# Reordering the ScalarE and VectorE work at the start of a SwiGLU stage, and one load at the start of the kernel

**Profiler page.** The page is one execution under the profiler, slowest core; times in us unless marked ns, Lnnn a source line. Parts: engine busy times, 40 slices in busy tenths (PEclk is TensorE's granted clock), DMA queues, the critical chain, the costliest instruction groups (busy, mean ns, idle before and its releaser), DMA issues.

```text
span 3059.3 us, 62511 instructions
## 1 busy us (share of the span) xinstructions
PE 2949.1 (96%) x26858; PEld 2520.1 (82%) x26858; DVE 1617.2 (53%) x2012; ACT 999.0 (33%) x1690; POOL 1433.4 (47%) x991
## 2 busy tenths in 40 slices
PE   8999999989988889999999999999999999999998
PEld 7888888788887878998788888887898788888887
DVE  6332643266665653234966664555232876665452
ACT  4122211234433442233433331222232533333222
POOL 4555454334543444426644442445625655443344
PEclk9999999989989999999999999999999999999999
DMA  4433454321122212111223326454111123335642
GB/s 167 166 101 113 157 163 156 121 62 43 44 57 68 57 55 95 45 43 42 97 111 138 138 111 261 179 200 158 42 42 55 69 110 124 138 124 216 232 155 85
DMA packets 176011, 347.23 MB, mean 113 GB/s; under 512 B 47232, under 2 KB 104576, under 8 KB 170112
## 3 DMA queue, kind: packets, MB, share of 16 engines
q1 hardware_dynamic: 175744, 343.35, 32.4%
HBM read 240.53 MB, written 102.76 MB: 112 GB/s over the span
## 4 chain that ended last, share of the span: by engine, by line
PE 71%; DVE 6%; issue 3%; DMA 1%; ACT 1%; POOL 0%; SPq 0%; DVEq 0%; ACTq 0%
PE ps L2168 28%; PE ps L1617 21%; PE ps L2120 6%; PE ps L1723 2%; PE ps L1887 2%; PE ps L1889 2%; PE ps L1871 2%; PE ps L1841 1%; DVE tu L2447 1%; DMA w_raw<-in_weights 1%; PE ps L1968 1%; PE ps L1772 1%; PE ps L1827 1%; PE ps L1795 1%; PE ps L1816 1%
## 5 line engine op out<-in xcount | busy, mean ns | idle before, releaser
L796 POOL TENSOR_TENSOR w_lo<-w_raw,w_hi 128x512 fp32r<-128x512 f32 x256 | 381.6, 1514 | 517.9 <-ACT w_hi L1082 514.6
L1617 PE MATMUL ps<-a_hi,w_hi 128*128 128x512 f32 x1140 | 446.2, 391 | 15.8 <-DVE a_lo L2347 9.8
L1617 PE MATMUL ps<-a_lo,w_hi 128*128 128x512 f32 x1140 | 444.4, 390 | 0.0
L1082 ACT ACTIVATE w_hi<-w_raw 128x512 fp32r<-128x512 f32 x256 | 147.1, 623 | 671.9 <-PE ps L1617 537.5
L1617 PE MATMUL ps<-a_hi,w_lo 128*128 128x512 f32 x1140 | 351.5, 390 | 0.0
L2168 PE MATMUL ps<-a_hi,w_hi 128*128 128x512 f32 x800 | 312.1, 390 | 4.1 <-ACT p_t L1448 2.3
L2168 PE MATMUL ps<-a_hi,w_lo 128*128 128x512 f32 x800 | 311.3, 389 | 0.0
L2168 PE MATMUL ps<-a_lo,w_hi 128*128 128x512 f32 x800 | 311.2, 389 | 0.0
L1617 PEld LDWEIGHTS ps<-a_hi,w_hi 128*128 128x128 f32 x1140 | 214.6, 188 | 62.0 <-DVE a_lo L2347 9.8
L1617 PEld LDWEIGHTS ps<-a_hi,w_lo 128*128 128x128 f32 x1140 | 214.3, 188 | 44.9
L1617 PEld LDWEIGHTS ps<-a_lo,w_hi 128*128 128x128 f32 x1140 | 214.6, 188 | 44.1 <-issue 0.2
(11 more groups left out here) (366 smaller groups left out, 6645.6 us busy)
## 6 DMA issues: line engine op xcount, KB each, us to landing
w_raw<-in_weights SPq DMA_DIRECT2D x228, 512.0 KB, 4.1
hidden<-hid SPq DMA_DIRECT2D x44, 1024.0 KB, 3.8
zT<-z_out SPq DMA_DIRECT2D x44, 512.0 KB, 3.8
a_hi<-hidden SPq DMA_DIRECT2D x44, 512.0 KB, 8.2
a_lo<-hidden SPq DMA_DIRECT2D x44, 512.0 KB, 9.3
w_raw<-kvw SPq DMA_DIRECT2D x32, 512.0 KB, 3.2
suv<-zT SPq DMA_DIRECT2D x16, 512.0 KB, 4.9
x<-in_xT SPq DMA_DIRECT2D x16, 512.0 KB, 5.7
```

The costliest lines, as they stand in the source:

```text
L796: pool.tensor_tensor(low_t[:, u, part, :], w_raw[:, u, part, :], high[:, u, part, :].bitcast(F32), ALU.subtract).then_inc(S["w_lo_done"], 1)
L1082: act.activation(split_into(pair)[0][:, u, part, :], w_raw[:, u, part, :], ACT.Copy).then_inc(S["w_hi_done"], 1)
L1617: mm = pe.matmul(to[:, nb, 0:w], wt[:, u, k, :], r[:, k, nb * w:(nb + 1) * w], start=(k == 0 and r is hi_in and wt is w_hi), stop=(k == kn ...
```

**Timings so far.**

| | before |
|---|---|
| median of 3 runs | 3061.12 us (3053.07 to 3075.24) |
| the profiled execution | 3061.12 us, span 3059.3 us |
| mean granted TensorE clock | 0.983 |
| TensorE busy | 2949.1 us (96%) |
| VectorE busy | 1617.2 us (53%) |
| GpSimd busy | 1433.4 us (47%) |
| ScalarE busy | 999.0 us (33%) |

**Task.**

```python
def swiglu(h, w_gate, w_up, w_down):
    return (jax.nn.silu(h @ w_gate) * (h @ w_up)) @ w_down

z = rmsnorm(x, norm1_g[l]) @ w_in[l]
...
x = x + mem_cross_attn(rmsnorm(x, norm2_g[l]), mem, mem_norm_g[l],
                       wq_x[l], wk_x[l], wv_x[l], wo_x[l])
x = x + swiglu(rmsnorm(x, norm3_g[l]), w_gate[l], w_up[l], w_down[l])
return rmsnorm(x, norm_f_g)            # D_FF = 2816
```

**Modification.** The load of the gains is issued third instead of first. At the start of the SwiGLU stage the high and low parts of the difference block `x_dif` (`dif_high`, `dif_lo`) move behind those of `t2` and `t4`, `t3_hi` and `silu(0)` move ahead of the copies of pair 1, the low part of `t4` moves ahead of the first gate tile, and the low part of `t3` and two weight sums move behind it; the counts of the waits follow. For pair 2 the special order is dropped: `copy_5(2)` now stands behind `hidden_hi(1)`, and `hidden_raw(1)` behind `weight_sum_3(3)`, as for all later pairs. The first pairs of the down projection take the loop's order of ScalarE work too.

```diff
@@ sync
-            sp.dma_start(gain[:], gains).then_inc(S["in_first"], 16)
             load_job(0, 0, ROW_IN)
             sp.dma_start(in_raw[:, 0, :], xT[0, :, 0:TB]).then_inc(S["in_first"], 16)
+            sp.dma_start(gain[:], gains).then_inc(S["in_first"], 16)
@@ scalar
-                act.wait_ge(S["values_half"], since("values_half", HALF * hf + 1))
-                for k in range(HT):
-                    dif_high(k)
                 for j in range(HT):
                     act.wait_ge(S["t_raw"], since("t_raw", T_RAW * hf + HT + j + 1))
                     act.activation(t2_hi[:, j, :], t2_raw[:, j, :], ACT.Copy).then_inc(S["t_hi"], 1)
...
                 act.activation(t4_hi[:], t4_raw[:], ACT.Copy).then_inc(S["t_hi"], 1)
+                act.wait_ge(S["values_half"], since("values_half", HALF * hf + 2))
                 act.wait_ge(S["met_rows"], since("met_rows", hf + 1))
                 act.activation(rstd[:], ps[:, 4:6, :].rearrange("p a b -> p (a b)"), ACT.Copy).then_inc(S["t_hi"], 1)
+                for k in range(HT):
+                    dif_high(k)
+                act.activation(t3_hi[:], t3_raw[:], ACT.Copy).then_inc(S["t_hi"], 1)
                 high(1, 2)
+                silu(0)
                 copy_1(1)
                 high(1, 3)
-                act.activation(t3_hi[:], t3_raw[:], ACT.Copy).then_inc(S["t_hi"], 1)
                 copy_5(1)
                 high(1, 4)
-                silu(0)
                 q_d = q_ff + FF_TILES
                 for p in range(1, FF_TILES):
                     if p > 1:
                         copy_1(p)
                     if p > 1 and p + 1 < FF_TILES:
                         high(p + 1, 0, 6)
-                    if p == 2:
-                        copy_5(p)
                     hidden_hi(p - 1)
-                    if p > 2:
+                    if p > 1:
                         copy_5(p)
...
                 copy_1(D1)
                 copy_5(D1)
-                high(D1 + 1, *operand_order(D1 + 1)[:-1])
-                copy_1(D1 + 1)
-                high(D1 + 1, operand_order(D1 + 1)[-1])
-                copy_5(D1 + 1)
-                high(D1 + 2, *operand_order(D1 + 2))
-                for p in range(D1 + 2, D1 + PAIRS_OUT):
+                for p in range(D1, D1 + PAIRS_OUT):
                     more = p + 1 < D1 + PAIRS_OUT
-                    copy_1(p)
+                    if p > D1:
+                        copy_1(p)
                     if more:
                         high(p + 1, 0, 6)
-                    copy_5(p)
+                    if p > D1:
+                        copy_5(p)
@@ tensor
                     if p == 1:
-                        pe.wait_ge(S["t_hi"], since("t_hi", T_HI * hf + 10))
+                        pe.wait_ge(S["t_hi"], since("t_hi", T_HI * hf + 6))
...
-                    sevens(p, free if p > 1 else (S["stat_rt"], n0 + 2), (4, 5, 6, 7) if p == 1 else None)
+                    sevens(p, free if p > 1 else (S["stat_rt"], n0 + 2), (6, 6, 7, 7) if p == 1 else None)
@@ vector
-                for k in range(HT):
-                    dif_lo(k)
                 dve.wait_ge(S["stat_rt"], n0 + 2)
                 dve.reciprocal(row_rs[:], row_rt[:]).then_inc(S["rstd_done"], 1)
...
-                low_block(t2_hi, t2_lo, t2_raw, 8)
-                weight_sum_4(1)
-                weight_sum_2(1)
+                low_block(t2_hi, t2_lo, t2_raw, 4)
+                low_block(t4_hi, t4_lo, t4_raw, 5)
+                for k in range(HT):
+                    dif_lo(k)
+
                 dve.wait_ge(S["job_done"], 2 * q_ff + 1)
-                dve.wait_ge(S["t_hi"], since("t_hi", T_HI * hf + 10))
+                dve.wait_ge(S["t_hi"], since("t_hi", T_HI * hf + 6))
                 dve.tensor_tensor(gate_t[:], flat(slot(0)), rstd[:], ALU.mult).then_inc(S["job_out"], 1)
                 dve.wait_ge(S["job_out"], 2 * q_ff + 1)
                 dve.sem_inc(S["gate_s"], 1)
-                low_block(t3_hi, t3_lo, t3_raw, 11)
-                low_block(t4_hi, t4_lo, t4_raw, 9)
+                weight_sum_4(1)
                 dve.wait_ge(S["job_done"], 2 * q_ff + 2)
                 dve.tensor_tensor(up_t[:], flat(slot(1)), rstd[:], ALU.mult).then_inc(S["job_out"], 1)
+                weight_sum_2(1)
                 hidden_raw(0)
                 dve.sem_inc(S["job_done"], 2 * FS)
+                low_block(t3_hi, t3_lo, t3_raw, 11)
                 hidden_lo(0)
...
                     part(p - 1, "c21", "um")
-                    if p == 2:
-                        hidden_raw(p - 1)
+                    if more:
                         weight_sum_3(p + 1)
-                    else:
-                        if more:
-                            weight_sum_3(p + 1)
-                        hidden_raw(p - 1)
+                    hidden_raw(p - 1)
                     if more:
                         weight_sum_1(p + 1)
```

More of the change, by code:

```diff
@@ L2771, in dif_lo @@
                 def dif_lo(k):
-                    dve.wait_ge(S["t_hi"], since("t_hi", T_HI * hf + k + 1))
+                    dve.wait_ge(S["t_hi"], since("t_hi", T_HI * hf + HT + 2 + k + 1))
                     dve.scalar_tensor_tensor(a_lo[:, k, N2], x_dif[:, k, N2], scale(k), a_hi[:, k, N2].bitcast(F32),
```

**Outcome.** Run time went up by 0.97%.

The changed kernel takes 3093.34 us (median of 8 runs, 3086.76 to 3104.68) where the kernel before takes 3064.49 us beside it (8 runs, 3052.61 to 3075.24). The ratio is 1.0097, with a 95% interval of 1.0069 to 1.0126: about 30 us slower.

The account below looks back on a forecast made before the run. TensorE, busy for 96% of the span, was taken as the bound. From 3061 us, 6 us were added for pair 2's copy and 0.4 taken off for the gains' load: about 3066 us, range 3053 to 3075 us.

Parts of the forecast that it names:

- The down projection's order: First pairs of the down projection, ScalarE's order: the change there gives back about nothing.
- the change touches TensorE only where the SwiGLU stage opens: Whole kernel: TensorE, busy 96% of the span, is touched only at the SwiGLU opening, once in each half of the tokens.
- Pair 2's copy: SwiGLU stage, ScalarE: copy of pair 2's second product begins about 3 us later, all lost by TensorE; 6 us over both halves.
- The opening: SwiGLU opening: 2.4 us wait before pair 1's last product goes, but TensorE waits for the difference block instead; about zero.
- The gains' load: Load of the gains, issued third instead of first: gives back at most its issue slot of 0.40 us.
- The way to the other side: SwiGLU opening: VectorE's new order removes both waits and the clock dip; gives back about 8 us, ending near 3053 us.
- within 1% of before: Whole kernel's time: 98% chance of within 1%, 1% for faster and 1% for slower by over 1%.

**Why the prediction was wrong.**

The main cause of the measured outcome is two statements of ScalarE's program: the copies out of PSUM (`copy_5`) of the second block product of pair 2, in the SwiGLU stage, and of pair D1+1, in the down projection, were set behind work that waits for a weight load or for VectorE, and TensorE waited for them 15.5 us in all, in four places (2.3 us before), with a lower clock behind them. With these two copies alone moved back, the changed kernel took 1.0009 times the time of before (0.9989 to 1.0029) instead of 1.0097.

- **The down projection's order was put at "about nothing". This step failed, and it is about half of the loss.** The prediction held that the change touches TensorE only where the SwiGLU stage opens, and gave the down projection no row and no reading of ScalarE's order. With this order alone put into the kernel before, the time rose by 0.43% (0.20 to 0.67), some 13 us. The copy of pair D1+1 stood behind the high part of weights whose load was issued at 1988.87 us and landed at 1993.92, and began at 1995.06. TensorE had begun the last matmul that it could do at 1991.57 and then waited 3.73 us for the copy. In the kernel before, ScalarE stood 5.93 us for the same load, but with that copy done. Moving the one copy back took the down projection from 4.75 and 7.93 us over before, in the two halves, to -1.05 and +0.48.

- **Pair 2's copy was to come about 3 us late, for 6 us in both halves. The mechanism was right, the term too small.** The copy did wait for the hidden tile's high part, that for gate x up, and that for the weight sum behind GpSimd, as forecast. TensorE's wait for it grew from 0.8 to 3.8 us in the first half, the 3 us of the sum. That the size came out is partly luck: counted from the matmul at 1413.27 us (1419.60 in the changed kernel), GpSimd let the weight sum begin 0.5 us sooner, where the prediction took off 1.5 to 2 us, and the sum then took 0.69 us instead of the 1.66 us put in for it. What the term left out is the clock: in the 3.50 us behind the wait it was 0.56 on average, with 9 matmuls, where 15 took 3.00 us at full clock. Moving this copy back alone shortened the two SwiGLU stages by 3.3 and 4.3 us, in single traces. In time, restoring pair 2's order in the changed kernel on ScalarE and VectorE lowered the ratio from 1.0097 to 1.0055, 13 us, with intervals that overlap slightly; moving the copy back where that of pair D1+1 was back already lowered it from 1.0043 to 1.0009, 10 us, with intervals that overlap too. The time with this copy alone moved back did not show a gain (1.0110, 1.0066 to 1.0154, four runs). So the 6 us were 10 to 13, and this share is known less well than the sum of both copies.

- **The opening was put at about zero. This came near.** With the opening and the load alone the kernel took 1.0009 times the time of before (0.9978 to 1.0041), and its two SwiGLU stages were 1.99 and 1.65 us longer. In each half TensorE waits 4.3 us for the difference block's low part, as forecast, and no longer waits 2.4 us before pair 1's last product.

- **The gains' load was to give back at most 0.40 us.** The first matmul starts at 9.62 us instead of 9.75: 0.13 us.

- **The way to the other side, both waits gone and no dip of the clock, did not come about.** The wait of 2.4 us went, but one of 4.3 us came and that of 0.8 us grew to 3.8, and the dips became more: in the 3.50 us behind the difference block the mean clock was 0.54, behind the copy 0.56.

- **The sum and the range.** 3066 us was the sum of one term of 6 us and three near zero (the opening, the down projection and the gains' load); the time was 3093.34, over the range's end of 3075. Terms read from waits alone left out what the clock takes after a wait, and a part of the diff that was not traced through its engine's order was counted as free. In the SwiGLU stage and the down projection of both halves, TensorE's waits at the block products grew by 16.8 us and the stages by 25.2 us; with both copies moved back the stages grew by 2.15 - 1.13 + 1.95 - 0.14 = 2.8 us. That the time stayed within 1% of before, which the prediction held all but certain, is luck: it is 0.97%, with an interval up to 1.26%.

That ScalarE could not pass the load to reach a copy that was ready agrees with the Trainium skill, "PSUM — Partial Sum Buffer", section "Engine vs sequencer instructions", which says that the queues of ScalarE, VectorE and GpSimd are strictly first in, first out. The trace agrees: ScalarE idled 5.18 us ahead of the high part at 1994.00, while the product to be copied was done: at 1991.57 TensorE had already begun the last matmul of the product after it.

That the clock falls behind a wait agrees with the Trainium skill, "TensorE: Matmul & The Clock Gate", Part 1, which says that a gate sets TensorE's clock by how busy the engine was recently, to one of two levels, 1.2 or 2.4 GHz. The trace agrees: the means of 0.54 and 0.56 behind the waits lie near the lower level, and matmuls start 0.43 us apart there, against 0.23 us ahead of the wait.

**What to carry to other kernels.**

A copy that frees or feeds an accumulator should stand, in its engine's program, ahead of anything that waits for a later tile's load; making a special case at a stage's start regular can undo exactly that, since a loop's order is safe only once the loads run ahead (here TensorE waited for 4 of the 50 copies of this kind, each near the start of a stage). For every statement moved, ask which semaphore it will stand behind on its engine, and when that comes at the first trips, and price a wait of TensorE with the matmuls lost to the clock behind it (here 16.8 us of added waits went with 25.2 us). The longest wait of a stage need not be the one to mend: 4.3 us for an operand cost about 2 us in each half, since waits of 3.3 us went in exchange, while 3 us more for a copy were lost whole, and the clock behind them too.

**What was not expected of the hardware.**

The mixing stage, the same instructions in the traces of all eight kernels, took from 618.3 us (3.44 us less than before) to 636.3 us (14.48 more). The six that took longer than in the kernel before have a lower granted clock, 0.90 to 0.92. From 600 to 1260 us the kernel before has, in the busy-time table,

```profile
600.00:1260.00 660.00, 593.95 (x15375) 532.75 (x15374) 375.18 (x686) 252.79 (x513) 293.76 (x226) 0.94 0.21 58
```

and the kernel with the down projection's order alone

```profile
600.00:1260.00 660.00, 598.26 (x15253) 535.22 (x15252) 373.41 (x683) 250.80 (x508) 289.16 (x225) 0.90 0.21 57
```

The clock alone does not rank them: the changed kernel, also at 0.90, took 6.12 us more than before, and the kernel with both copies moved back 13.48 us more at 0.92. A stretch that nobody changed can hide or feign an effect of 10 us, so the stretches that a change touches have to be compared by themselves, beside the medians of many runs. What makes the clock differ there between executions of the same instructions was not tried.

Even a stretch behind one wait differs. In the first half's SwiGLU stage the changed kernel and the kernel with only the copy of pair D1+1 moved back run the same statements and show the same waits of 4.3 and 3.8 us. In the 8 us behind these waits the clock was 0.80 and 0.79 in the one (28 matmuls each) and 0.61 and 0.66 in the other (22 and 24), and the stage took 2.4 us longer there.
